# Expert dots with the token vectors in PSUM, and the first tile's exponentials and GELUs between the query copies

### Which function is being tuned?

```python
def peer_block(xb, wq, keys, u_tab, v_tab):          # xb: 128 tokens x 1024
    q = (xb @ wq).reshape(T, PEER_HEADS, 2, PEER_HALF_DIM)         # 8 heads, 2 x 128
    s = jnp.einsum('thpd,hpkd->thpk', q, keys)
    sv, si = lax.top_k(s, PEER_TOPK)                               # 16 of 128, twice
    cand = (sv[:, :, 0, :, None] + sv[:, :, 1, None, :]).reshape(T, PEER_HEADS, 256)
    cidx = (si[:, :, 0, :, None] * N_KEYS + si[:, :, 1, None, :]).reshape(T, PEER_HEADS, 256)
    top_s, pos = lax.top_k(cand, PEER_TOPK)
    eidx = jnp.take_along_axis(cidx, pos, axis=-1)
    g = jax.nn.softmax(top_s, axis=-1)
    u = jnp.take(u_tab, eidx, axis=0)
    act = jax.nn.gelu(jnp.einsum('thkd,td->thk', u, xb))
    v = jnp.take(v_tab, eidx, axis=0)
    return jnp.einsum('thk,thkd->td', g * act, v)
```

### Which lines change?

The token vectors of a tile are loaded into SBUF as before, then copied by ScalarE into two buffers in PSUM, in the four banks 4 to 7, which the retrieval does not use, and the dots read them there. The load of a later tile waits for a copy and no longer for dots. ScalarE's program for groups 0 to 5 (the exponential of the next group, then the GELU of this one) moves between the query copies, one group after each of the copies 16, 24, 32, 40, 48 and 56.

```diff
+    BESIDE = 6
-        bank = [ctx.enter_context(nc.psum_tensor(f"bank{i}", [P, H], f32)) for i in range(8)]
+        bank = [ctx.enter_context(nc.psum_tensor(f"bank{i}", [P, H], f32)) for i in range(4)]
+        h2_psum = [ctx.enter_context(nc.psum_tensor(f"h2_psum{u}", [P, D], f32)) for u in range(2)]
+        bank += [h2_psum[u][:, j * H:(j + 1) * H] for u in range(2) for j in range(2)]
...
             def load_h2(i):
                 if i >= 2:
-                    sp.wait_ge(u_dotted, P * (i - 1))
+                    sp.wait_ge(h2_copied, i - 1)
...
+            def copy_h2(i):
+                act.wait_ge(h2_cur_loaded[i % 2], 16 * (i // 2 + 1))
+                if i >= 2:
+                    act.wait_ge(u_dotted, P * (i - 1))
+                for j in range(2):
+                    last = nc.scalar.activation(h2_psum[i % 2][:, j * H:(j + 1) * H], h2_cur[i % 2][:, j * H:(j + 1) * H], ACT.Copy)
+                last.then_inc(h2_copied, 1)
...
-            NQ = 2 * PH * NT // 2
-            for c in range(NQ):
-                copy_q(c)
-                if c % 2 == 1 and c >= 3:
-                    copy_scores(c // 2 - 1)
-                if c == FIRST_EXP:
-                    soft_exp(0)
-            copy_scores(NQ // 2 - 1)
-            for f in range(NF_ALL + 3 * PH):
+            def act_slot(f):
                 i, h = f // PH, f % PH
                 if f + 1 < NF_ALL:
                     soft_exp(f + 1)
...
+                if h == 4 and i + 1 < NT:
+                    copy_h2(i + 1)
                 if f < NF_ALL:
                     gelu_dots(f)
+
+            NQ = 2 * PH * NT // 2
+            for c in range(NQ):
+                copy_q(c)
+                if c % 2 == 1 and c >= 3:
+                    copy_scores(c // 2 - 1)
+                if c == FIRST_EXP:
+                    copy_h2(0)
+                    soft_exp(0)
+                if c > FIRST_EXP and c % PH == 0:
+                    act_slot(c // PH - 2)
+            copy_scores(NQ // 2 - 1)
+            for f in range(BESIDE, NF_ALL + 3 * PH):
+                act_slot(f)
...
             def dot_batch(f, b):
                 i = f // PH
                 if f % PH == 0 and b == 0:
-                    dve.wait_ge(h2_cur_loaded[i % 2], 16 * (i // 2 + 1))
+                    dve.wait_ge(h2_copied, i + 1)
...
-                    STT(dot_junk[k % 2], u_slot[s % URING], 1.0, h2_cur[i % 2], ALU.mult, ALU.mult,
+                    STT(dot_junk[k % 2], u_slot[s % URING], 1.0, h2_psum[i % 2][:, :], ALU.mult, ALU.mult,
```

More of the change, by code:

```diff
@@ L244, in build_block @@
         v_landed = [sem(f"v_landed{s}") for s in range(VRING)]
+        h2_copied = sem("h2_copied")
         h2_cur_loaded = [sem("h2_cur_loaded0"), sem("h2_cur_loaded1")]
```

### Where does the old version spend its time?

The page is one execution under the profiler, slowest core; times in us unless marked ns, Lnnn a source line. Parts: engine busy times, 40 slices in busy tenths (PEclk is TensorE's granted clock), DMA queues, the critical chain, the costliest instruction groups (busy, mean ns, idle before and its releaser), DMA issues.

```text
span 4368.8 us, 27970 instructions
## 1 busy us (share of the span) xinstructions
PE 2962.5 (68%) x7912; PEld 935.3 (21%) x7912; DVE 2266.1 (52%) x5167; ACT 563.7 (13%) x875; POOL 2306.0 (53%) x2070
## 2 busy tenths in 40 slices
PE   6999999999990036556566665556566566565677
PEld 2444444445880000000000000000000000000111
DVE  5345520023109986666656665665766576566400
ACT  3056620001111100000000000000100000000000
POOL 1000000010105567767777776777777777777765
PEclk8999999999995556776776676777677776767799
DMA  6310011033747899999998998999999999999998
GB/s 252 116 34 26 29 43 42 34 120 125 251 147 267 275 326 371 372 345 376 377 371 334 365 376 338 372 360 369 350 384 376 346 372 376 339 374 359 379 369 318
DMA packets 348518, 1218.29 MB, mean 279 GB/s; under 512 B 42039, under 2 KB 58551, under 8 KB 346718
## 3 DMA queue, kind: packets, MB, share of 16 engines
q0 software_dynamic: 294912, 1073.87, 65.6%
q1 hardware_dynamic: 36270, 103.53, 6.5%
q10 hardware_dynamic: 17200, 39.33, 2.9%
HBM read 1195.58 MB, written 21.00 MB: 278 GB/s over the span
## 4 chain that ended last, share of the span: by engine, by line
PE 33%; POOL 29%; DMA 19%; issue 10%; DVE 6%; ACT 1%; DVEq 1%; ACTq 0%; SPq 0%; POOLq 0%
DMA lru<-in_v,vidx 18%; POOL lru L493 15%; PE bank L1115 15%; POOL xs L482 14%; PE bank L1318 6%; PE bank L1281 5%; DVE wgt L1008 4%; PE bank L1248 3%; PE bank L1184 1%; PE bank L1089 1%; PE bank L1291 1%; PE bank L1155 0%; PE bank L1149 0%; DVE hT L798 0%; DVEq L1011 0%
## 5 line engine op out<-in xcount | busy, mean ns | idle before, releaser
L1008 DVE SCALAR_TENSOR_TENSOR wgt<-xs,wgt 128x1024 bf16<-128x1024 f32 x1024 | 1239.4, 1225 | 709.2 <-DMA xs<-in_u,eidx 681.1
L482 POOL DMA_INDIRECT xs<-in_u,eidx x1024 | 1117.6, 1091 | 688.5 <-DVE wgt L1008 349.4
L493 POOL DMA_INDIRECT lru<-in_v,vidx x1024 | 1148.4, 1121 | 344.7 <-issue 265.4
L1318 PE MATMUL bank<-lru,hT 128*32 128x512 f32 x2048 | 899.9, 924 | 582.2 <-DMA lru<-in_v,vidx 578.5
L1318 PE MATMUL bank<-lru,yT 128*32 128x512 f32 x2048 | 819.4, 833 | 496.6 <-DMA lru<-in_v,vidx 491.6
L1115 PE MATMUL bank<-hT,wgt 128*128 128x512 f32 (+1 forms) x1280 | 529.1, 574 | 10.8 <-ACT lru L635 4.9
L470 POOL TENSOR_TENSOR xs<-xs,wgt 128x1024 f32<-128x1024 f32 x8 | 20.5, 2594 | 877.8 <-DVE wgt L917 877.8
L1318 PEld LDWEIGHTS bank<-lru,hT 128*32 128x32 f32 x2048 | 128.9, 135 | 1348.0 <-DMA lru<-in_v,vidx 1155.5
L1318 PEld LDWEIGHTS bank<-lru,yT 128*32 128x32 f32 x2048 | 121.0, 128 | 1191.6 <-DMA lru<-in_v,vidx 1044.9
L1115 PEld LDWEIGHTS bank<-hT,wgt 128*128 128x128 f32 x1280 | 244.7, 191 | 290.7 <-issue 278.6
L1281 PE MATMUL bank<-ybT,hT 128*128 128x256 f32 x1024 | 232.4, 381 | 0.0
(11 more groups left out here) (188 smaller groups left out, 2177.0 us busy)
## 6 DMA issues: line engine op xcount, KB each, us to landing
hT<-in_wq ACTq DMA_DIRECT2D x59, 512.0 KB, 3.9
ybT<-in_w_mod SPq DMA_DIRECT2D x10, 2048.0 KB, 8.0
wgt<-in_w_in SPq DMA_DIRECT2D x36, 512.0 KB, 4.2
xs<-in_u,eidx POOLq DMA_INDIRECT x1024, 6.2
lru<-in_v,vidx POOLq DMA_INDIRECT x1024, 6.3
key_scores<-hT ACTq DMA_DIRECT2D x32, 256.0 KB, 3.5
wgt<-key_scores SPq DMA_DIRECT2D x64, 128.0 KB, 6.1
hT<-in_w_mod SPq DMA_DIRECT2D x2, 2048.0 KB, 18.1
```

What stands on the lines that cost most here:

```text
L482: pool.indirect_dma_start(out=u_slot[s % URING], out_offset=None, in_=t_in["u"], in_offset=bass.IndirectOffsetOnAxis(ap=eidx[:, at:at + 1] ...
L493: pool.indirect_dma_start(out=v_slot[n % VRING], out_offset=None, in_=t_in["v"], in_offset=bass.IndirectOffsetOnAxis(ap=vidx[:, at:at + 1] ...
L1008: STT(dot_junk[k % 2], u_slot[s % URING], 1.0, h2_cur[i % 2], ALU.mult, ALU.mult, accum_out=dots[:, (f % 2) * TOPK + k:(f % 2) * TOPK + k ...
L1318: last = mm(bank[h][32 * j:32 * j + 32, :], w_mask[i % 2][:, j * 1024 + g * 32:j * 1024 + (g + 1) * 32], v_slot[s][:, h * H:(h + 1) * H], ...
```

### What were the times without the change?

| | |
|---|---|
| time, median of 3 runs | 4360.41 us |
| the profiled execution | 4370.62 us, span 4368.8 us |
| TensorE, matmuls | 2962.5 us busy (68%) |
| VectorE | 2266.1 us (52%) |
| GpSimd | 2306.0 us (53%) |
| ScalarE | 563.7 us (13%) |
| gathers, share of the 16 DMA engines' span | 65.6% |

### What was predicted before the run?

VectorE was taken to bound the first tile, the DMA engines everything from the second on. Six groups beside the queries won 118 us (1493 against 1375), cut to 110 for bursts and weight loads: 4250 us, range 4215 to 4300.

### Faster or slower?

The edit saved 7.0% of the run time.

The kernel after takes 4059.73 us (median of 4 runs, 4057.11 to 4062.65), the kernel before beside it 4364.93 us: a ratio of 0.9301, 95% interval 0.9282 to 0.932. The profiled execution has a span of 4060.8 us.

What follows compares the result with a forecast made beforehand.

Steps and rivals of the forecast that it cites:

- The first tile runs beside the queries, in lockstep, 42 us a group, last query at about 1375 us, and the end moves by 110 us: First tile: six groups run beside the queries; seventh group's middle at 1375 instead of 1493 us, 118 us won, 110 taken.
- 18 us had been taken: First tile, after an exponential: VectorE needs about 18 us for naming, eight dots and picks until the GELU can run.
- 24 us had been taken: Queries beside the first tile: TensorE runs only two ahead, so the other six add about 24 us per group.
- If the granted clock fell to 0.50 in each stall and stayed there, the kernel would be slower: TensorE's queries: six would cost 47 us, a group 65 us, the kernel about 4381 us; chance of slower 0.03.
- From the second tile on the DMA engines bound the kernel, 0.96 of the time busy: Later stage: DMA engines at 0.96 are the limit, so work moved ahead of 1307 us moves the end by as much.
- The dots themselves stay, since an operand in PSUM costs VectorE the same: VectorE's dots: a 512-wide operation with a PSUM operand takes 0.684 us, in line with 1.225 us for 1024 from SBUF.

### Why was the prediction wrong in size: it took the DMA engines for the limit, and it was GpSimd held by VectorE?

**The main cause.** In the kernel before, GpSimd issues a gather of `u` and one of `v` in turn, and a gather that starts beside a dot with two SBUF operands is held until the dot ends (single ones took 1.64 and 1.71 us instead of 0.94, the longest 1.99; of 691 that started with at least 0.15 us of a dot to go, 681 were held). In the mean that made 1.091 and 1.121 us, and with 0.30 us between gathers 2.81 us for a pair of 1.05 MB: 373 GB/s, about what it moved in its fuller stretches (mostly 365 to 379 in the page's slices). With the token vectors in PSUM a dot holds nothing (of 867 such gathers none took longer than 0.95 us); GpSimd could do a pair in 2 x (0.94 + 0.30) = 2.48 us, and what limits the full stretches then is the transfers, at 409 GB/s or 2.56 us a pair. With this half of the change alone the kernel took 4188.48 us instead of 4366.75: 178 us of the 305. With the order on ScalarE alone it took 4242.43 us: 124 us, most of it because the first tile's dots now run beside the queries (the first gather of `v` starts 130 us sooner).

Point by point:

- *The first tile runs beside the queries, in lockstep, 42 us a group, last query at about 1375 us, and the end moves by 110 us.* The course was right, and the gain a little small. The GELUs stand 40.9 us apart, the last of the queries' matmuls starts at 1363.6 us instead of 1305.4, the first gather of `v` comes 130 us sooner, and the order alone gave 124 us. That 42 us came so close is partly luck: from a group's exponential to the GELU behind it 18 us had been taken, and it was 13; from that GELU to the next exponential 24 us had been taken, and it was 28.
- *If the granted clock fell to 0.50 in each stall and stayed there, the kernel would be slower.* It did not: in a stretch of 40 us beside the stalled queries the granted clock was 0.93 in the mean, between its levels of 1.00 (2.4 GHz) and 0.50 (1.2 GHz), and 0.92 from 1120 to 1365 us, so most of the stretch was at the higher one.
- *From the second tile on the DMA engines bound the kernel, 0.96 of the time busy.* This step failed. Busy was not bound. With gathers of `v` of half the bytes the kernel before took 4406.18 us, no less, at 269 GB/s. The share of 0.96 went with 364 GB/s; the kernel after reached 1.03 and 409 GB/s, with gathers that land in 10.8 us instead of 6.2, and it did gain from half the bytes (3906.15 us instead of 4059.73). The limit before was GpSimd: in 1000 us of that stage it was busy for 759 us with 681 gathers, and 0.30 us of issue behind each makes 204 us more, 963 in all.
- *The dots themselves stay, since an operand in PSUM costs VectorE the same.* True of the dot, 1220 ns against 1225, and wrong as a conclusion, as it put this half of the change at nothing and it was worth 178 us: the place of the operand has its price on another engine. Writing the product to PSUM with both operands left in SBUF gave 4378.08 us and gathers as long as before, so it is the reading of both operands from SBUF and not VectorE's traffic as a whole.

The trace of the kernel before had the sign of it: the gathers of `v`, all of one size and issued from one engine, had a minimum of 0.932 us, a median of 0.940, a mean of 1.121 and a maximum of 1.986. A fixed piece of work with such a tail is being held, and the timeline names the holder.

The Trainium skill, "SBUF — State Buffer", section "Who interferes with whom", says that a VectorE instruction with two SBUF inputs contends with a GpSimd instruction that reads SBUF, as its second input comes through the shared read interface. Its section "Summary: rules for kernel authors" says that the second to issue is blocked until the first finishes. This trace agrees where the gather, whose row numbers lie in SBUF, starts second: it ends 0.80 to 0.82 us behind the dot's end. The other way round it shows no such wait: 854 dots start while a gather is under way, and they take 1.225 us in the mean, as all dots do, and 1.254 at most. The section "Who interferes with whom" also says that a DMA never contends with a compute engine; here the transfers reached 409 GB/s beside the dots, and it was the issue that was slow.

Not all of the held time came back. Over the whole kernel before, the gathers lie 348 us above 0.937 us each, and 27 us of that come before the first gather of `v`. With the operand in PSUM alone 178 us were won. Most of the rest was cut off by the limit on the transfers: from the first gather of `v` to the last of `u` the kernel before took 2549 us, the kernel after 2368, and the kernel after with half the bytes of `v` 2250. With half the bytes of `v` in both kernels they stood at 4406.18 and 3906.15 us, 500 us apart. If the order is worth its 124 us there too, which was not measured, the operand is worth 376, and the gathers of the two runs differ by 408 us of held time (439 and 32).

### What carries over to other kernels?

Where GpSimd issues gathers beside VectorE, put one of VectorE's two tensor operands in PSUM if a bank is free, the more so for one that many instructions read again, as here one copy serves 128 dots. Before calling a stage bound by DMA from a high busy share, look at the time to landing and at the issuing engine: if its instructions plus their issue gaps fill the stage, as here (963 of 1000 us), fewer bytes need not win anything. And a group whose mean lies well over its minimum, with a fixed amount of work, is held by something: look at what overlaps the long ones.

### What did the runs show of the hardware that was not expected?

- A dot with both operands in SBUF holds a gather that starts within it; the gather then ends 0.80 to 0.82 us after the dot, up to 1.99 us in all instead of 0.94. With one operand in PSUM, gathers within dots took 0.93 to 0.95 us.
- Not only dots hold gathers. In the kernel after 71 gathers still take longer than 0.96 us, the longest 1.96; 70 of them start within another VectorE instruction that reads two tensors from SBUF, and end 0.81 to 0.82 us after it.
- 128 rows of 4 KB a gather, two streams: 409 GB/s held over stretches of 50 us and more, at a busy share of 1.03; 364 GB/s showed as 0.96 and 269 GB/s, with half-size rows in one stream, as 0.83. The share says little of what is left.
- Writing the unused product to PSUM made the dot 1240 ns instead of 1225 and the kernel 0.2% slower.
- Fetching a quarter less made the kernel before 0.9% slower; its gathers started earlier within the dots and were held 91 us longer in sum (439 against 348).
